# Last quarter of the state-space scan shared by two engines, third quarter scanned earlier

## The diff under test

For the last quarter GpSimd makes the real half alone (three operations). VectorE makes the imaginary half with three operations behind the remainder of gate 9, in the buffers `sv` of its scan. Two new semaphores, `im_used` and `im_made`, order the readers: ScalarE's high parts that overwrite the scan's buffers, and `ssm_out(3)`. VectorE's scan of the third quarter is moved ahead of the normalisation of the HGRN2 heads and of the copy `turned(3)`.

```diff
@@ GpSimd, the loop over quarters
                     pool.tensor_tensor(re, gr, ct, ALU.mult)
+                    if pr == 3:
+                        pool.tensor_tensor(sp_[0], gi, st, ALU.mult).then_inc(S("scan_used"), 1)
+                        pool.wait_ge(S("scan_used"), 4 * l + pr + 1)
+                        pool.tensor_tensor(re, re, sp_[0], ALU.subtract).then_inc(S("states"), 2)
+                        continue
                     link(pool.tensor_tensor(sp_[0], gi, st, ALU.mult))
@@ ScalarE
                 act.wait_ge(S("scan_used"), 4 * l + 4)
+                act.wait_ge(S("im_used"), L)
                 high_part("gate", l, 10)
...
                 act.wait_ge(S("states"), 2 * (4 * l + 4))
+                act.wait_ge(S("im_made"), L)
                 high_part("wout", l, 2, 0)
@@ TensorE
                 def ssm_out(pr):
                     pe.wait_ge(S("states"), 2 * (4 * l + pr + 1))
+                    if pr == 3:
+                        pe.wait_ge(S("im_made"), L)
@@ VectorE
                 turned(1)
+                scan(2)
                 dve.wait_ge(S("ho_rms"), L)
...
                 turned(3)
-                scan(2)
                 turned(5)
                 scan(3)
...
                 low_part("gate", l, 9)
+                ct, st = pair(cos_t, 3), pair(sin_t, 3)
+                dve.wait_ge(S("states_used"), 3 * l + 2)
+                dve.wait_ge(S("scan"), 4 * (4 * l + 4))
+                dve.tensor_tensor(sv[0], xr[1], st, ALU.mult)
+                dve.tensor_tensor(sv[1], xi[1], ct, ALU.mult).then_inc(S("im_used"), 1)
+                dve.wait_ge(S("im_used"), L)
+                dve.tensor_tensor(him[1], sv[0], sv[1], ALU.add).then_inc(S("im_made"), 1)
                 taken(dve, "gate", l, 7)
```

## The computation

```
bu_re = einsum('bsgc,gpc->bsgp', ug, bb_re);  bu_im likewise with bb_im
h[t]  = a * h[t-1] + bu[t]          # complex, 16 groups x 64 states
y     = einsum('bsgp,gcp->bsgc', h_re, c_re) - einsum('bsgp,gcp->bsgc', h_im, c_im)
y     = gelu(y + d_skip * u);  y = y * sigmoid(y @ w_glu + b_glu);  return y @ w_out
g     = sigmoid(gates).reshape(bsz, seq, 3, 1024)
mixed = g[:, :, 0] * y_ssm + g[:, :, 1] * y_hg + g[:, :, 2] * y_att
```

## Baseline

| | |
|---|---|
| median of 3 runs | 1679.96 us (1674.95 to 1680.15) |
| profiled execution, its own time | 1676.65 us |
| its span | 1674.8 us |
| TensorE busy | 1640.2 us (98%) |
| VectorE busy | 1355.4 us (81%) |
| ScalarE busy | 986.5 us (59%) |
| GpSimd busy | 305.9 us (18%) |
| GpSimd's six operations of the last quarter, second layer | 3.23, 3.31, 1.30, 1.25, 2.24, 3.28 us |

### One profiled run, no edit

The page is one execution under the profiler, slowest core; times in us unless marked ns, Lnnn a source line. Parts: engine busy times, 40 slices in busy tenths (PEclk is TensorE's granted clock), DMA queues, the critical chain, the costliest instruction groups (busy, mean ns, idle before and its releaser), DMA issues.

```text
span 1674.8 us, 22649 instructions
## 1 busy us (share of the span) xinstructions
PE 1640.2 (98%) x8865; PEld 1395.6 (83%) x8865; DVE 1355.4 (81%) x1228; ACT 986.5 (59%) x863; POOL 305.9 (18%) x390
## 2 busy tenths in 40 slices
PE   8999999999999999999999999999999999999997
PEld 8887879999898878788888888888888888888885
DVE  4778884454577988788999888898888998989997
ACT  4215424534332543577777777777777777777774
POOL 7827310790423641000000000000000000000000
PEclk9999999999999999899999999999999999999999
DMA  9442366555444235699999899999999999999992
GB/s 285 136 134 64 126 220 208 193 184 177 130 130 150 79 118 185 233 379 371 351 368 386 319 365 376 363 365 372 335 370 370 358 364 336 365 376 363 369 375 109
DMA packets 224885, 454.63 MB, mean 271 GB/s; under 512 B 7338, under 2 KB 69852, under 8 KB 224780
## 3 DMA queue, kind: packets, MB, share of 16 engines
q1 hardware_dynamic: 223168, 448.33, 75.4%
q0 software_dynamic: 1504, 4.82, 1.0%
q10 hardware_dynamic: 108, 0.03, 0.0%
HBM read 452.09 MB, written 1.05 MB: 271 GB/s over the span
## 4 chain that ended last, share of the span: by engine, by line
PE 89%; DVE 6%; POOL 2%; ACT 1%; issue 1%; POOLq 0%; DVEq 0%
PE bank L1085 85%; PE bank L1568 1%; PE bank L1324 1%; PE bank L1170 1%; ACT prob L922 0%; DVE h_att L1800 0%; POOL sp L759 0%; PE bank L1652 0%; POOL him L764 0%; POOL hre L758 0%; PE bank L1334 0%; DVE xi L1864 0%; DVE lk L1784 0%; DVE lq L1783 0%; DVE xr L1861 0%
## 5 line engine op out<-in xcount | busy, mean ns | idle before, releaser
L1712 DVE TENSOR_TENSOR split<-raw,split 128x2048 fp32r<-128x2048 f32 x336 | 767.7, 2293 | 88.9 <-ACT split L824 84.4
L824 ACT ACTIVATE split<-raw 128x2048 fp32r<-128x2048 f32 x336 | 646.5, 1924 | 189.2 <-PE bank L1085 189.2
L1085 PE MATMUL bank<-split,xe_h 128*128 128x512 f32 x1792 | 575.0, 393 | 1.1 <-DVE xe_l L2054 1.1
L1085 PEld LDWEIGHTS bank<-split,xe_h 128*128 128x128 f32 x1792 | 336.4, 188 | 72.3 <-DVE split L1712 2.0
L1085 PE MATMUL bank<-split,xe_l 128*128 128x512 f32 x896 | 349.0, 390 | 0.0
L1085 PE MATMUL bank<-split,et_h 128*128 128x512 f32 x896 | 286.3, 390 | 0.0
L676 POOL TENSOR_SCALAR stat<-stat 128x1 f32<-128x1 f32 (+1 forms) x10 | 2.6, 261 | 1158.0 <-DVE stat L2149 982.6
L1085 PEld LDWEIGHTS bank<-split,et_h 128*128 128x128 f32 x896 | 168.2, 188 | 34.7
L1085 PEld LDWEIGHTS bank<-split,xe_l 128*128 128x128 f32 x896 | 168.4, 188 | 33.4
L1085 PE MATMUL bank<-split,et_l 128*128 128x512 f32 x448 | 174.4, 389 | 0.0
L1704 DVE TENSOR_TENSOR split<-raw,split 128x2048 fp32r<-128x2048 f32 x33 | 79.1, 2401 | 81.3 <-ACT split L816 81.3
(11 more groups left out here) (424 smaller groups left out, 2387.7 us busy)
## 6 DMA issues: line engine op xcount, KB each, us to landing
raw<-in_moe_w_gate_dram SPq DMA_DIRECT2D x112, 1024.0 KB, 7.1
raw<-in_moe_w_up_dram SPq DMA_DIRECT2D x112, 1024.0 KB, 7.3
raw<-in_moe_w_down_dram SPq DMA_DIRECT2D x112, 1024.0 KB, 6.7
raw<-in_w_in_dram SPq DMA_DIRECT2D x36, 1024.0 KB, 5.2
raw<-in_ffn_w_gate_dram SPq DMA_DIRECT2D x11, 1024.0 KB, 5.4
raw<-in_ffn_w_up_dram SPq DMA_DIRECT2D x11, 1024.0 KB, 5.5
raw<-in_ffn_w_down_dram SPq DMA_DIRECT2D x11, 1024.0 KB, 5.3
raw<-in_w_o_dram SPq DMA_DIRECT2D x8, 1024.0 KB, 5.2
```

The source lines that it names most:

```text
L824: act.activation(whi[(N_SPLIT + j) % SPLIT], raw[s], ACT.Copy).then_inc(S("hi_full"), 1)
L1085: ins = pe.matmul(dst, lhs, rhs, start=start, stop=stop)
L1712: dve.tensor_tensor(wlo[m], raw[s], whi[m].bitcast(F32), ALU.subtract).then_inc(S("lo_full"), 1)
```

## Expected

TensorE was taken to bound the stage in both layers, except at one wait for GpSimd. Minus 3.3 us, plus 3.5 to 5.5 us per layer, the clock's 1.7 us cancelling, with 2 us taken in all, gave 1682 us, range 1676 to 1688.

## Measured

Run time stayed within half a per cent, up by 0.22%.

| | before | after |
|---|---|---|
| median of 20 runs | 1678.34 us (1671.82 to 1682.05) | 1680.91 us (1677.74 to 1686.07) |
| ratio to before | | 1.0022, 95% interval 1.0013 to 1.0031 |
| span of the profiled execution | 1674.8 us | 1677.5 us |
| TensorE waits at states products, both layers | 6.6 us | 9.9 us |

The account below looks back on a forecast made before the run.

Parts of the forecast that it names:

- The wait of 3.3 us goes.: After the gate 9 product in each layer, TensorE's 3.3 us wait for GpSimd's last-quarter states was to disappear.
- the states would be there near 600 us: The last quarter's states were to be ready near 600 us, before gate 9 ends at 603.2.
- VectorE's share: Behind the remainder of gate 9, VectorE's own part of the last quarter was to add about 2.8 us.
- Gate 8 would wait for bank 6.: On TensorE, gate 8 was to wait 3.5 to 5.5 us per layer, with bank 6 free near 578.8 to 580.8.
- The size of the new wait: TensorE's new wait, placed at gate 8 for bank 6, was to be 3.5 to 5.5 us per layer.
- 8.0 us plus perhaps 2 us: VectorE's moved scan of the third quarter: 8.0 us, perhaps 2 us more beside GpSimd's second quarter.
- the clock's cost move rather than go: The clock might fall at gate 8's stall instead of the old wait; its 1.7 us stood on both sides.
- The way to a faster kernel that the prediction named: Gate 8's stall stays near 3.5 us at full clock, returning 1.7 us per layer: 1676 us; faster by over 0.3%: chance 0.12.
- The sum: Per layer minus 3.3 plus 3.5 to 5.5 us, clock on both sides; both layers plus 0.4 to 4.4, taken as 2.

## Review

### Why the prediction was right in direction and size, and where it named the wrong wait

**The main cause.** The scan of the third quarter, moved ahead of the norm of the heads, holds back that norm, the operation that empties PSUM bank 4, and TensorE's first states product (`ssm_out(0)`, which opens the bank of the state-space output) wants that bank. It waited 7.5 us in the second layer, where the wait of 3.3 us that the change removes stood later. About 4.8 us of the 7.5 us come from GpSimd, whose second quarter runs beside the moved scan and makes it last 11.3 us. With GpSimd's second quarter put behind that scan it lasted 6.6 us, the wait was 2.7 us (the granted clock was 1.00 ahead of both waits), and the kernel had a median of 1675.78 us (ratio to before 0.9988, 0.9978 to 0.9999) where the whole change had the ratio 1.0022 (1.0013 to 1.0031).

**The two parts of the change.** With the quarter shared alone the ratio was 0.9997 (0.9984 to 1.001); with the early scan alone it was 1.0015 (1.0005 to 1.0025). The loss goes with the early scan.

**What stays open.** A fall of the clock early in the first layer, ahead of everything that the kernels change, costs one execution 5 to 7 us (17.5 to 19.2 us from the second quarter's scan to the fourth quarter's inputs, 12.6 us without it). It stands in the profiles of the whole change, of the quarter shared alone, of the early scan alone and of the scan put behind the norm, and not in those of the kernel before and of the one with GpSimd held back. If such falls come oftener in the timed runs of one kernel than of another, part of each ratio is theirs, and no run here tells them apart. They aren't the whole cause: the kernel with the quarter shared alone had the fall in its profile and was no slower than before, and the second layer, where neither the profile before nor the one after has such a fall, shows the loss.

**"The wait of 3.3 us goes."** Right. In the profile after, the last states product waits for nothing and takes 1.84 us instead of 3.59 us. The reason given, that the states would be there near 600 us, was not the one that acted: they were there near 605.5 us, because the last scan and GpSimd's quarters came later too. Gate 9 had come later still and ended near 612.6 us, so they had 7 us to spare. VectorE's share cost 4.2 us (601.33 to 605.47) and not 2.8 us, since its two products took 1.75 us each beside GpSimd; this lay off the path.

**"Gate 8 would wait for bank 6."** This step failed. The copy does come late, but TensorE stops ahead of gate 8, at the first states product, for bank 4; between the two stand the rest of that product and four transposes. The plan of the banks has "ho" and then "ssy" on bank 4, so this could be read before the run. With the scan put between the norm and the copy that empties bank 6, the predicted wait appeared: gate 8 waited 6.3 us for bank 6 in the second layer, with a ratio of 1.0015 (1.0006 to 1.0024). Both banks have to come free ahead of the scan: with the scan in its old place, behind both, neither wait stood.

**The size of the new wait.** Predicted 3.5 to 5.5 us, measured 7.5 us in the second layer. The term that was mis-sized is the scan: 8.0 us plus perhaps 2 us was allowed, 11.3 us were measured. The scan of 8.0 us in the kernel before already had part of GpSimd's work beside it; alone it takes 6.6 us. In the slowed scan the pairs of scan instructions take 3.23 and 3.28 us, against 1.27 and 1.25 us alone, and the difference of two SBUF products takes 1.42 us against 0.69 us. The sum of the other two products, begun at 568.92 just before GpSimd's second quarter (569.08), takes 0.69 us in both, and GpSimd's first operation takes 1.66 us against 1.27 us. The products of PSUM and SBUF take 0.67 to 0.69 us in both. The Trainium skill, page "SBUF — State Buffer", section "SBUF: two separate sides", says that a VectorE instruction with two SBUF inputs and a GpSimd instruction that reads SBUF exclude each other for a whole instruction. By that rule a two-SBUF row grows when GpSimd has begun first, and a PSUM row doesn't; the trace agrees.

**The clock.** The prediction let the clock's cost move rather than go. Right, and it grew: behind the wait of 7.5 us the clock was 0.50 for 3.7 us. The way to a faster kernel that the prediction named, a wait near 3.5 us with the full clock behind it, had neither: the wait was longer, and even behind the wait of 2.7 us, with GpSimd held back, the clock was 0.58 for 4.0 us. From the start of the fourth quarter's input products to the end of gate 8 TensorE took 12.78 us before (569.57 to 582.35) and 23.04 us after (568.75 to 591.79), 10.26 us more, of which 7.5 us are the wait and about 2.8 us the clock and what starts behind it. From there to gate 10 it took 27.74 us and then 22.63 us, 5.11 us less. The second layer loses 5.15 us up to gate 10.

**The sum.** Predicted plus 0.4 to 4.4 us, measured plus 3.7 us (0.22% of 1678.34), and 1682 us against a median of 1680.91 us. The sum came out partly by luck: 5.15 us in one layer of one trace would give 10 us in two. In the first layer of the profile after, the clock had fallen to 0.5 ahead of the moved scan. TensorE reached the first states product late and waited 2.4 us there. Such a pass hides much of the new wait: from the fourth quarter's inputs to gate 10 that layer took 37.87 us (147.30 to 185.17), 1.73 us less than before (39.60 us, 145.54 to 185.14). How often it happens among the timed runs no profile here tells, so the split of the 3.7 us between the layers stays open. That sharing the quarter can't by itself gain the removed 3.3 us was not in the sum: with it alone a new wait of 2.6 us stood ahead of gate 10, for the remainder that VectorE makes later, and the clock fell to 0.59 behind it.

### What to carry to other kernels

Before an operation is moved ahead on one engine, list every buffer and PSUM bank that the operations it jumps over set free, and find the first user of each on the engine that bounds the stage; here the earliest user made the wait (7.5 us), and with its bank free the next one did (6.3 us). A moved operation also gets new neighbours on the other engines: take its duration from a stretch with the same neighbours. A wait put on an engine with slack can be worth more than the overlap it gives up: with GpSimd's second quarter held back TensorE's wait fell from 7.5 to 2.7 us.

### What the hardware showed that was not expected

TensorE's granted clock fell to 0.50, the lower of its two levels (1.2 GHz against 2.4 GHz), with no wait ahead of it. The fall came where it did 64-column products, transposes and products of 32 rows, and it was busy all the time by the profile (first layer after the change: 1.90 us of 1.90 us busy at 0.50). The same stretch of the kernel before kept 1.00 in its profile. The code up to the fall is the same in all six kernels. In their profiles the time from the second scan to the fourth quarter's inputs shows the fall in four first layers and one second layer: 17.5 to 19.2 us where the others have 12.6 to 12.9 us. So a difference of 5 us between two single traces can stand ahead of everything that a change touched.
